# Expert rows as the stationary operand of the weighted sum, with weights made pick by pick

### What does this kernel compute?

```python
g = jax.nn.softmax(best_s, axis=-1)
u = expert_u[idx]
act = jax.nn.gelu(jnp.einsum('cd,chkd->chk', xb, u).astype(jnp.float32), approximate=False)
w = (g * act).astype(xb.dtype)
return jnp.einsum('chk,chkd->cd', w, expert_v[idx])
```

### Which lines change?

v is the stationary operand, in eight pieces of 128 features, and `weighted[:, j, :]` (128x32) the moving one. All 256 products add into one bank as features by tokens, with one start and one stop. GELU and the weight are made for each pick alone: up to pick 24 the weight of pick j - 1 follows the dot product of pick j, from then on that of pick j follows its own. One operation (`scalar_tensor_tensor`) makes the weighted matrix in place of two. The copy to SBUF and the fold are gone. The gain `final` is multiplied into the residual after its squares are summed, and the norm's factor is applied last.

```diff
-PICK_STEP = 4
+LAGGED = PICKS - 8
...
-        acc_banks = [bank[1], bank[2]]
+        expert_sum = bank[2][:, 0:DC * OWN].rearrange("p (c n) -> p c n", n=OWN)
...
-            for j in range(0, PICKS, PICK_STEP):
-                act.wait_ge(s["dots_set"], j + PICK_STEP)
-                nc.scalar.activation(pick_w[:, j:j + PICK_STEP], dots[:, j:j + PICK_STEP], ACT.Gelu).then_inc(s["gelu_set"], 1)
+            for j in range(PICKS):
+                act.wait_ge(s["dots_set"], j + 1)
+                nc.scalar.activation(pick_w[:, j:j + 1], dots[:, j:j + 1], ACT.Gelu).then_inc(s["gelu_set"], 1)
 
             log_exp_tables()
-            act.wait_ge(s["v_used"], PICKS)
-            nc.scalar.activation(acc_sb[:, 0:512], acc_banks[0][:, :], ACT.Copy).then_inc(s["acc_set"], 1)
...
             for j in range(PICKS):
-                if j % PICK_STEP == 0:
-                    pe.wait_ge(s["weighted_set"], j // PICK_STEP + 1)
+                pe.wait_ge(s["weighted_set"], j + 1)
                 pe.wait_ge(rows_landed[j % ROW_SLOTS], 16 * (j // ROW_SLOTS + 1))
-                rows = slice(j % GROUPS * OWN, (j % GROUPS + 1) * OWN)
-                for half in range(2):
-                    ins = nc.tensor.matmul(acc_banks[half][rows, :], weighted[:, j, :], rows_of(j)[:, D + 512 * half:D + 512 * (half + 1)],
-                                           start=(j < GROUPS), stop=(j >= PICKS - GROUPS))
+                for c in range(DC):
+                    ins = nc.tensor.matmul(expert_sum[:, c, :], rows_of(j)[:, D + c * P:D + (c + 1) * P], weighted[:, j, :],
+                                           start=(j == 0 and c == 0), stop=(j == PICKS - 1 and c == DC - 1))
                 ins.then_inc(s["v_used"], 1)
 
 
-            pe.wait_ge(s["acc_set"], 2)
-            fold(bank[3], acc_sb, range(DC)).then_inc(s["folded"], 1)
             sum_own(OWN)
...
             def weigh(j):
-                picks = slice(j, j + PICK_STEP)
-                dve.wait_ge(s["gelu_set"], j // PICK_STEP + 1)
-                step(nc.vector.tensor_tensor(pick_w[:, picks], pick_w[:, picks], gate[:, picks], ALU.mult))
-                settle()
-                shape = [P, PICK_STEP, OWN]
-                nc.vector.tensor_tensor(weighted[:, picks, :], cst2("same_token").unsqueeze(1).broadcast_to(shape),
-                                        pick_w[:, picks].unsqueeze(2).broadcast_to(shape), ALU.mult).then_inc(s["weighted_set"], 1)
-
+                dve.wait_ge(s["gelu_set"], j + 1)
+                nc.vector.scalar_tensor_tensor(out=weighted[:, j, :], in0=cst2("same_token"), scalar=pick_w[:, j:j + 1],
+                                               in1=gate[:, j:j + 1].broadcast_to([P, OWN]), op0=ALU.mult,
+                                               op1=ALU.mult).then_inc(s["weighted_set"], 1)
+
+            settle()
             dve.wait_ge(s["token_x_set"], 2)
             for j in range(PICKS):
...
-                if j >= PICK_STEP and j % PICK_STEP == PICK_STEP // 2:
-                    weigh(j - PICK_STEP // 2 - PICK_STEP)
-            weigh(PICKS - PICK_STEP)
+                if 0 < j <= LAGGED:
+                    weigh(j - 1)
+                if j >= LAGGED:
+                    weigh(j)
 
 
             dve.wait_ge(s["v_used"], PICKS)
-            nc.vector.tensor_copy(acc_sb[:, 512:1024], acc_banks[1][:, :]).then_inc(s["acc_set"], 1)
-            dve.wait_ge(s["folded"], 1)
-            add_gated(bank[3], gate_f)
+            add_gated(bank[2], gate_f)
             dve.wait_ge(s["own_resid_set"], 2)
             own_squares(own_resid, 1)
+            step(nc.vector.tensor_tensor(own_resid[:, :, :], own_resid[:, :, :], over_tokens(vcols("final"), DC), ALU.mult))
+            settle()
             dve.wait_ge(s["rstd_set"], 6)
-            step(nc.vector.tensor_tensor(result[:, :, :], own_resid[:, :, :], over_chunks(rstd[:, 0:OWN], DC), ALU.mult))
-            settle()
-            nc.vector.tensor_tensor(result[:, :, :], result[:, :, :], over_tokens(vcols("final"), DC), ALU.mult).then_inc(s["result_set"], 1)
+            nc.vector.tensor_tensor(result[:, :, :], own_resid[:, :, :], over_chunks(rstd[:, 0:OWN], DC), ALU.mult).then_inc(s["result_set"], 1)
```

More of the change, by code:

```diff
@@ L414, in build @@
         pick_w = put("pick_w", [P, PICKS])
-        acc_sb = put("acc_sb", [P, D])
         own_add = put("own_add", [P, DC, OWN])
@@ L436, in build @@
             gate_shift_set gate_exp_set expert_set dots_set gelu_set weighted_set v_used
-            acc_set folded result_set out_stored vector_step scalar_step cond_landed
+            result_set out_stored vector_step scalar_step cond_landed
         """.split()
```

### Where does the old version spend its time?

One profiled execution on the slowest core, in us unless ns is written; L12 is line 12 of the kernel. 1 busy time (PEld: TensorE's weight loads), 2 busy tenths in 40 slices (PEclk: granted clock), 3 DMA queues, 4 the chain that ended last, 5 costly groups with the idle time before them and its releaser, 6 DMA issues.

```text
span 539.3 us, 7635 instructions; the slowest of 8 cores (534.0 to 539.3 us)
## 1 busy us (share of the span) xinstructions
PE 432.8 (80%) x2990; PEld 342.4 (63%) x2990; DVE 336.3 (62%) x701; ACT 198.6 (37%) x393; POOL 78.0 (14%) x115
## 2 busy tenths in 40 slices
PE   6799998899999999999999999997988402222335
PEld 2579986667799999999999998786634200000002
DVE  0777778772779787877878755743533993443442
ACT  1853226974574435344353443643412110000001
POOL 2400110000301111101110000400000633333100
PEclk9699999999999999999999999998988655656656
DMA  8999979000999999999997554699431699999970
GB/s 215 341 225 307 323 227 325 12 2 15 275 320 337 347 302 350 336 328 327 331 306 248 191 167 140 204 315 344 161 110 47 205 330 345 341 343 339 346 241 10
DMA packets 32883, 134.51 MB, mean 249 GB/s; under 512 B 3952, under 2 KB 4336, under 8 KB 28496
## 3 DMA queue, kind: packets, MB, share of 16 engines
q0 software_dynamic: 14704, 71.63, 40.8%
q1 hardware_dynamic: 18000, 62.35, 35.5%
q10 hardware_dynamic: 144, 0.06, 0.1%
HBM read 133.87 MB, written 0.16 MB: 249 GB/s over the span
## 4 chain that ended last, share of the span: by engine, by line
PE 68%; DMA 16%; DVE 6%; ACT 4%; issue 3%; POOL 2%; POOLq 0%; DVEq 0%; ACTq 0%
PE psum L1091 15%; PE psum L962 12%; PE psum L964 11%; PE psum L963 11%; DMA front_rows<-experts,expert 7%; DMA back_rows<-experts,expert 5%; PE psum L1176 3%; PE psum L1344 3%; DMA line_consts<-const 2%; PE psum L1063 2%; DMA ring<-weights 2%; PE psum L1049 2%; PE psum L1182 1%; PE psum L1122 1%; POOL front_rows L608 1%
## 5 line engine op out<-in xcount | busy, mean ns | idle before, releaser
L962 PE MATMUL psum<-x_high,w_high 128*128 128x256 f32 (+1 forms) x528 | 151.9, 288 | 6.4 <-DVE x_low L1409 3.4
L964 PE MATMUL psum<-x_high,ring_low 128*128 128x256 f32 (+1 forms) x528 | 150.0, 284 | 0.0
L963 PE MATMUL psum<-x_low,w_high 128*128 128x256 f32 (+1 forms) x528 | 149.7, 284 | 0.0
L1372 DVE TENSOR_TENSOR ring_low<-ring,w_high 128x1024 fp32r<-128x1024 f32 x96 | 116.6, 1220 | 15.8 <-ACT w_high L656 15.8
L962 PEld LDWEIGHTS psum<-x_high,w_high 128*128 128x128 f32 x528 | 100.6, 191 | 11.7 <-issue 10.2
L656 ACT ACTIVATE w_high<-ring 128x1024 fp32r<-128x1024 f32 x96 | 98.4, 1052 | 19.3 <-DMA ring<-weights 13.8
L963 PEld LDWEIGHTS psum<-x_low,w_high 128*128 128x128 f32 x528 | 100.8, 191 | 1.0 <-issue 0.2
L964 PEld LDWEIGHTS psum<-x_high,ring_low 128*128 128x128 f32 x528 | 100.7, 191 | 0.0
L1344 PE MATMUL psum<-front_rows,weighted 128*32 128x512 f32 x80 | 20.7, 1010 | 50.4 <-DVE weighted L1860 50.4
L795 ACT ACTIVATE silu_sb<-psum 128x256 f32<-128x256 f32 x22 | 8.5, 387 | 98.2 <-PE psum L964 98.2
L1344 PEld LDWEIGHTS psum<-front_rows,weighted 128*32 128x32 f32 x80 | 3.9, 159 | 63.3 <-DVE weighted L1860 56.5
(11 more groups left out here) (282 smaller groups left out, 619.2 us busy)
## 6 DMA issues: line engine op xcount, KB each, us to landing
ring<-weights SPq DMA_DIRECT2D x110, 512.0 KB, 10.8
ada_later<-w_ada POOLq DMA_DIRECT2D x36, 512.0 KB, 9.5
ada_slots<-w_ada POOLq DMA_DIRECT2D x12, 512.0 KB, 9.1
late<-weights POOLq DMA_DIRECT2D x12, 512.0 KB, 14.1
ring<-weights_q SPq DMA_DIRECT2D x8, 384.0 KB, 3.0
bias<-bias_line POOLq DMA_DIRECT2D x3, 512.0 KB, 11.9
small_sb<-small POOLq DMA_DIRECT2D x1, 1536.0 KB, 15.4
x_in<-x_t SPq DMA_DIRECT2D x4, 272.0 KB, 9.7
```

The source lines that it names most:

```text
L962: nc.tensor.matmul(b[:, 0:n], cut_cols(high, c), xh, start=(c == 0), stop=False)
L963: nc.tensor.matmul(b[:, 0:n], cut_cols(high, c), xl, start=False, stop=False)
L964: ins = nc.tensor.matmul(b[:, 0:n], cut_cols(low, c), xh, start=False, stop=(c == DC - 1))
L1372: nc.vector.tensor_tensor(ring_low[:, u % RING, :], ring[:, u % RING, :], w_high[:, n % HIGHS, :].bitcast(F32), ALU.subtract).then_inc(s[" ...
```

### How fast was the old version?

| | before |
|---|---|
| median of 3 runs | 544.71 us (543.18 to 559.82) |
| profiled execution, own time | 542.01 us |
| its span, slowest core | 539.3 us |
| spans of the 8 cores | 534.0 to 539.3 us |
| mean granted clock of the cores | 0.880 to 0.891 |
| PE, DVE, ACT, POOL busy | 80%, 62%, 37%, 14% |
| HBM traffic | 134 MB, mean 249 GB/s |

### Did it help?

Change in run time: +3.3%.

The change made the kernel slower: 563.01 us against 544.67 us, a ratio of 1.0333 with a 95% interval of 1.0299 to 1.0366. The profiled execution took 561.05 us, with a span of 558.6 us on its slowest core.

A forecast was written before the change was run, and what follows sets the result against it. The prediction took DMA to bound the expert stage, with the new products hidden. Savings of 4.8 us at the end, 0.46 for the gain and 0.5 for slots, about 5.8 off 544.7, gave 539.0 us, range 535.0 to 542.0.

The forecast's parts named there:

- What bounds the stage before: Stage of the expert rows: bound by DMA, engines 0.98 and 1.00 busy at 340 and 331 GB/s.
- The rule that under 3.1 us a pick hides: TensorE in the expert stage: a pick's products stay hidden while they take less than the 3.1 us between landings.
- The price of a pick: New products on TensorE: priced like the old fold, some 2.1 us a pick instead of about 0.9.
- That a busy engine would do no worse: TensorE over 32 picks: not stated, but implied by pricing 67 us of products at the short fold's rate.
- That loads cost time: Slower case on TensorE: fresh stationary loads do not overlap, 5.1 us a pick, near 620 us; chance 0.04 for slower by over 2%.
- The end: From the last pick's dot product to the sum: no kept products, copy or fold, sum ready at 528.2, 4.8 us less.
- The final gain: After the sum: the gain moves from behind the norm's factor to beside it, 0.46 us off.
- The 0.5 us for slots that come free earlier: Gather queue: slots come free pick by pick instead of by fours, so next gathers are issued earlier, 0.5 us.

### Why was the prediction wrong?

The cause of the slowdown is the pace of the new products at TensorE's low clock. Each is one half of a product with a fresh 128x128 stationary operand and takes 213.8 ns at the granted clock of 0.50. Sixteen make a pick, 3.42 us, and one pick's rows land every 3.1 us or so. The stage was bound by transfers and became bound by TensorE: 512 instructions without a gap, 109.45 us, ending 23.2 us after the last weight was ready. The pace against the landings gives only some 10 of these 23 us (32 times 0.33 us). The rest is the last pick's own 3.4 us and the late start: the products began at 443.18, six picks' rows were there when TensorE was through with one, and the last weight came 86.3 us after the first product. So only a pick of at most 2.8 us could have been hidden (86.3 / 31). With half of the products left out from the third pick on, and everything else as changed, the kernel took 537.06 us, 0.9914 of the kernel before; the changed kernel took 563.01 us, 1.0333 of it. With only the old products, copy and fold put back it took 539.69 us (0.9975).

**What bounds the stage before, right.** The prediction read DMA at 0.98 to 1.00 busy as the limit of the kernel before. Where TensorE's time per pick stays below 2.8 us, the time is within 1% of before: 537.06 us with half of the products, 539.69 us with the old products (541.15 us for the kernel before, measured beside them), 538.04 us with 128 moving columns in place of 32 (542.09 us). The rule that under 3.1 us a pick hides was too generous, as it left out the picks that pile up before TensorE starts; at the 2.1 us forecast that would have made no difference.

**The price of a pick, wrong; this is the step that failed.** The prediction took the old fold as the price of the new form, 131 ns an instruction, "at a low clock", hence 2.1 us a pick that hides behind 3.1. The form was well matched, but the clock was not: the fold's fine stretches show 1.00 and 0.89, and in the stage the clock was 0.50 throughout. The same form takes 110 ns at 1.00 (44 instructions in 4.85 us, measured in the stage itself after dense products had raised the clock) and 213.8 ns at 0.50. At 3.42 us a pick the answer turns from hidden to exposed. In the kernel before, the clock of the 10 us from 530, 0.63, is a mean over a burst near 1.00 and mostly idle time at 0.50 (533 to 536 us); only such a mean makes the fold's clock look low.

**That a busy engine would do no worse, unspoken and wrong.** The idea that 67 us of steady work would run at least as fast as a short burst lay under the sum. The clock did not rise although TensorE was recorded as 1.00 busy for 109 us. With dense products ahead of the first pick, so that the stage was entered at 1.00, it was 0.50 within some 6 us. With 128 moving columns in place of 32 on the same loads, it rose from 0.50 to 1.00 some 4 us after the first pick and held between 445 and 524 us, and the kernel took 538.04 us. So a TensorE kept busy by loads with 32 moving columns each did not raise or hold the clock here, and the same loads with 128 did. The Trainium skill, "TensorE: Matmul & The Clock Gate", Part 1, says that the gate is set by how busy the engine has been of late. By the busy share recorded here the traces differ from that, and the measurement decides: the share was 1.00 at clock 0.50 in the changed kernel, and 0.6 at clock 1.00 with the old products handed over pick by pick.

**That loads cost time, right as a rival, with another price.** The prediction's slower case was that fresh loads are not hidden: 5.1 us a pick, near 620 us. TensorE did become the limit, and the loads are what it is busy with: 96 more moving columns on each cost nothing at 0.50 and let through as many instructions at 1.00 (48 in 5 us, against 44 in 4.85 with 32). But the price was 3.42 us, and the case was given a chance of 0.04. The Trainium skill, "TensorE: Matmul & The Clock Gate", section "LDWEIGHTS (loading the stationary operand)", has a load's time follow its number of columns and not the rows; by its formula 128 columns would be 107 ns, an estimate. An instruction here takes twice that at 0.50 (213.8 ns) and about that at 1.00 (110 ns), so the load is slowed with the clock as well.

**The end, right in kind.** In the changed kernel the saving at the end cannot be seen, as the products come last. With 128 moving columns it can: from the start of the last dot product (525.51) to the sum (530.40) it is 4.9 us in place of the 8.7 of before, where 3.9 was forecast. The product time of the last two picks was 5.58 us, since the clock was 0.51 again from 526 to 528. The final gain, moved beside the norm's factor, saved 0.4 us in the changed kernel, 3.78 us from sum to last operation (552.64 to 556.42) against 4.19 before; 0.46 was forecast. The 0.5 us for slots that come free earlier cannot be told: from the first to the last dot product it is 85.5 us before, 85.5 with 128 moving columns and 84.6 with the old products handed over singly (means of eight cores, one execution each), and 87.4 in the changed kernel. In all the time of the 128-column variant is 0.9913 of before. The forecast came to 0.990, but for the kernel as changed, so that this is near is no merit of its sum.

**Still open:** what raises and holds the clock. Four bfloat16 products of 512 columns behind each pick did not (0.50 throughout, 4.96 us a pick, 611.95 us); their operands were constants, and other values were not tried.

### What carries over to other kernels?

Before a product's price is carried from one place to another, read the granted clock in a stretch no longer than the burst that is priced, and again where it is to run; at 0.50 the same instruction costs twice. With few moving columns on each fresh stationary operand (32 here) the loads are the price and the clock may never rise, so work out both prices per unit. Hold the higher one against the time from the first product's start to the last input, divided by the units in it, and not against the pace of the landings alone: what has piled up at the start must be caught up too (2.8 us against 3.1 here). If it doesn't fit, columns that hide behind the loads can be added at no cost, which here went with a clock of 1.00 and gave back some 23 us; the 128-column variant took 0.9913 of the time of the kernel before (0.9878 to 0.9948).

### What did the runs show of the hardware that was not expected?

- A TensorE that is recorded as fully busy for 109 us stayed at 1.2 GHz to the end; the same count of loads with 128 moving columns in place of 32 reached 2.4 GHz some 4 us into the stage.
- Handing the old products over one pick at a time, and not four, took the clock in the stage from between 0.50 and 0.59 to 1.00 (from 460 us on), though TensorE was only 0.6 busy, with no gain that can be told in the kernel's time (ratio 0.9975, 0.9946 to 1.0005), as the stage waits for transfers.
- 128 moving columns cost no more than 32 behind a fresh load of 128: at 0.50 a stretch of one us holds 6 or 7 instructions with either, and at 1.00 there are 9.6 per us with 128 columns (48 in 5 us) and 9.1 with 32 (44 in 4.85 us).
- Old products of four picks, handed over together, took 3.66 us for 16 instructions at 0.50; one pick's four, handed over alone, took 1.90 us at 1.00.
